# RWKV-7 recurrence of a hybrid decoder layer: the inverse of each 64-token chunk by five block doublings

### What is the reference?

```python
def step(state, inp):                       # per head, 64x64 state, 1024 tokens
    r_t, w_t, k_t, v_t, kk_t, a_t = inp
    sa = jnp.einsum('bhvk,bhk->bhv', state, -kk_t)
    state = (state * w_t[:, :, None, :] + sa[..., None] * (kk_t * a_t)[:, :, None, :]
             + v_t[..., None] * k_t[:, :, None, :])
    return state, jnp.einsum('bhvk,bhk->bhv', state, r_t)
_, y = lax.scan(step, state0, (tm(rh), tm(wh), tm(kh), tm(vh), tm(kk), tm(ah)))
```

### What does the change do?

The inverse (now `W`) starts from its 2-row blocks, taken from the raw product with one mask, and five merges (4, 8, 16, 32, 64) double the block. Each merge forms `N W` (16 small matmuls), masks it on the copy out of PSUM (`crossing`, DVE), meanwhile transposes `W` with four 128x128 transposes and copies it out (`turned`, ACT), multiplies the two (16 matmuls) and adds the result into `W` (`merge`, DVE). The powers, their ten half copies on ACT, the masks of 32 and 64 on GpSimd and the product of the triangle with the values (`p_mv`) go. Four operands are turned with 128x128 transposes instead of small matmuls. The state map and the addition are both built from `H` = W^T B: a further product and an add give the corrected keys (`outer_keys`, `keys_out`), and `addition` is one set of 16 matmuls, not two. The weight buffers loaded ahead go from 10 of 14 to 14 of 16.

```diff
@@ -80,14 +79,10 @@
     put("flag", core * OWN + p >= 31)
     s = p % C
     t = np.arange(C)[None, :]
-    b16 = s // 16 == t // 16
-    b32 = s // 32 == t // 32
-    put("u_d", (s < t) & b16)
-    put("l_64", (s > t) & ~b32)
-    put("u_lt", s < t)
+    for n in range(6):
+        put(f"l_{2 << n}", (s > t) & (s >> n != t >> n) & (s >> n + 1 == t >> n + 1))
+    put("l_lt", s > t)
     put("u_le", s <= t)
-    put("l_d", (s > t) & b16)
-    put("l_32", (s > t) & ~b16 & b32)
     put("ident64", s == t)
     put("scan", np.broadcast_to(np.arange(512) % C != 0, (P, 512)))
     put("eps", np.full((P, 1), RMS_EPS))
...
-KEPT = 14 * 1024
+KEPT = 16 * 1024
 LATE_AT = WORK - 6 * 512
@@ -1061,9 +1056,9 @@
-LAST_SLOTS = [("key", 0), ("key", 1), ("decay", 0), ("rate", 0), ("key", 2), ("decay", 1), ("rate", 1), ("key", 3),
-              ("decay", 2), ("rate", 2), ("decay", 3), ("rate", 3), ("turned", 0), ("turned", 1)]
-LAST_AHEAD = 10
+LAST_SLOTS = [("turned", 0), ("turned", 1), ("turned", 2), ("turned", 3), ("key", 0), ("key", 1), ("decay", 0), ("rate", 0),
+              ("key", 2), ("decay", 1), ("rate", 1), ("key", 3), ("decay", 2), ("rate", 2), ("decay", 3), ("rate", 3)]
+LAST_AHEAD = 14
...
+            def turned(it, n):
+                wait(f"p_t{n}", it)
+                copy(T_, whole(0), f"t{n}")
...
+            def keys_out(it):
+                wait("k_out", it)
+                wait("p_mh", it)
+                add(Kts[it % 2], Kts[it % 2], whole(6), "km_out")
...
+            def transition(it):
+                wait("dg", it)
+                wait("p_p", it)
+                for f in range(2):
+                    last_ = dve.tensor_tensor(by_side(part(eight(D8, it), f)), by_side(DGs[it % 2][f]),
+                                              sides(4)[:, :, 2 * f:2 * f + 2], ALU.add)
+                last_.then_inc(sem("pp"), 1)
...
+            def crossing(it, n):
+                wait(f"p_x{n}", it)
+                dve.tensor_tensor(by_side(X), sides(1), mask(f"l_{n}"), ALU.mult).then_inc(sem(f"x{n}"), 1)
+            def merge(it, n):
+                W = by_side(Ws[it % 2])
+                wait(f"p_z{n}", it)
+                add(W, W, sides(1), f"z{n}")
+            def first_w(it):
+                wait("p_lm", it)
+                dve.tensor_tensor(by_side(Ws[it % 2]), NEW_LM[:, :, :, 0, :], mask("l_2"), ALU.mult).then_inc(sem("l_out"), 1)
+            def first_m(it):
+                wait("p_lm", it)
+                dve.tensor_tensor(by_side(Ms[it % 2]), NEW_LM[:, :, :, 1, :], mask("l_lt"), ALU.mult).then_inc(sem("mt_out"), 1)
+            def unit_diagonal(it):
+                wait("l_out", it)
+                add(Ws[it % 2], Ws[it % 2], IDENT8, "w1")
...
@@ -1486,54 +1461,73 @@
             for it in range(-1, ITS + 1):
                 nx, pv, now, more = it + 1, it - 1, 0 <= it < ITS, it + 1 < ITS
                 removal(it, 0)
+                if now:
+                    crossing(it, 4)
                 if more:
                     running_decay(nx)
+                if now:
+                    merge(it, 4)
+                if pv >= 0:
+                    keys_out(pv)
+                removal(it, 1)
+                if now:
+                    crossing(it, 8)
+                if more:
                     keys(nx)
...
                 if pv >= 0:
...
+                    transition(pv)
+                if now:
+                    merge(it, 8)
+                if pv >= 0 and own(pv):
+                    own_wait("p_mhr", pv)
+                    add(RK, RK, MHR_OUT, "rkm")
+                    if now:
+                        readers(pv)
+                removal(it, 2, 3)
+                if now:
+                    crossing(it, 16)
                 if more:
                     shrunk(nx)
...
+                if now:
+                    merge(it, 16)
+                    scan(it, 0)
+                if more and own(nx):
+                    bonus_in(nx)
+                if now:
                     if it == NORM_AT:
                         wait("norm", MEAN_)
                         dve.scalar_tensor_tensor(NORM, MEAN, -1.0 / HD, NORM, ALU.mult, ALU.add).then_inc(sem("norm"), 1)
...
+                    scan(it, 1)
+                    crossing(it, 32)
+                if more:
+                    first_w(nx)
+                if now:
+                    scan(it, 2)
+                    merge(it, 32)
+                if more:
+                    first_m(nx)
+                if now:
                     scan(it, 3)
...
+                    crossing(it, 64)
+                if more:
...
+            def straight(out, lhs, rhs, done):
+                for i in range(8):
                     for c in range(2):
                         r = rows(c)
...
+                        last_ = pe.matmul(out[r, i], lhs[r, i], rhs[r, i], start=True, stop=True)
+                last_.then_inc(sem(done), 1)
             def crossed(out, lhs, rhs, done):
                 for m in range(4):
...
+            def turn(b, src, done):
+                for m in range(4):
+                    last_ = pe.transpose(PS[:, b, P * m:P * m + P], flat(src[:, 2 * m:2 * m + 2, :]), cst(A, "ident"))
+                last_.then_inc(sem(done), 1)
...
+            def merge_in(it, n):
+                W, N = Ws[it % 2], Ns[it % 2]
+                wait(BEFORE[n], it)
+                if n == 4:
+                    wait("nr", it)
+                    wait("h", it - 1)
+                    if it == 0:
+                        pe.wait_ge(sem("tanh"), 2 * ITS)
+                crossed(sides(1), N, W, f"p_x{n}")
+                turn(0, W, f"p_t{n}")
+            def merge_out(it, n):
+                wait(f"x{n}", it)
+                wait(f"t{n}", it)
+                crossed(sides(1), T_, X, f"p_z{n}")
+            def outer_keys(it):
+                M = Ms[it % 2]
+                wait("h", it)
+                wait("mt_out", it)
+                if it + 1 < ITS:
+                    for n in ("v_out", "k_out"):
+                        wait(n, it + 1)
+                    for n in ("rb_out", "rk_out", "bonus"):
+                        own_wait(n, it + 1)
+                straight(whole(6), M, H, "p_mh")
+                if own(it):
+                    own_wait("hr", it)
+                    own_wait("rk_out", it)
+                    for h in range(2):
+                        for c in range(2):
+                            r = rows(c)
+                            last_ = pe.matmul(MHR_OUT[r, h], M[r, 2 * OWN_M + h], HR[r, h], start=True, stop=True)
+                    last_.then_inc(sem("p_mhr"), 1)
+            def transition(it):
+                wait("a_out", it)
+                if it + 1 < ITS:
+                    for n in ("a_out", "b_out"):
+                        wait(n, it + 1)
+                if it == ITS - 1:
+                    wait("norm", ROOT_)
+                crossed(sides(4), Ats[it % 2], H, "p_p")
+            def addition(it):
+                wait("v_out", it)
+                wait("km_out", it)
+                wait("pp", it)
+                crossed(sides(4), Kts[it % 2], Vts[it % 2], "p_q")
+            def reading(it):
+                At, Vt = Ats[it % 2], Vts[it % 2]
+                own_wait("rkm", it)
+                for a, b in CORNERS:
+                    pe.matmul(corner(0)[rows(b), a], At[rows(a), 2 * OWN_M + b], HR[rows(a), b], start=True, stop=True)
+                for a, b in CORNERS:
+                    last_ = pe.matmul(corner(1)[rows(b), a], Vt[rows(a), 2 * OWN_M + b], RK[rows(a), b], start=True, stop=True)
+                last_.then_inc(sem("p_y0"), 1)
...
+            def next_n(it):
+                wait("bh", it)
+                wait("ah", it)
+                if it == 0:
+                    wait("normed", 3)
+                if it == 1:
+                    wait("normed", ITS - 1)
+                own_wait("r2", it - 2)
+                own_wait("y0", it - 2)
+                wait("km_out", it - 2)
+                crossed(sides(6), Bf, AR[:, 0], "p_n")
+            def next_lm(it):
+                wait("kh", it)
+                wait("qq", it - 2)
+                for m in range(4):
+                    for a, b in CORNERS:
+                        last_ = pe.matmul(NEW_LM[rows(b), a, m], AR[rows(a), 0, 2 * m + b], BK[rows(a), :, 2 * m + b],
+                                          start=True, stop=True)
+                last_.then_inc(sem("p_lm"), 1)
...
+            def outer_inverse(it):
+                W, Bt = Ws[it % 2], Bts[it % 2]
+                wait("b_out", it)
+                wait("z64", it)
+                straight(whole(0), W, Bt, "p_h")
+                if own(it):
+                    for n in ("rb_out", "rk_out", "bonus"):
+                        own_wait(n, it)
+                    if it + 1 < ITS:
+                        wait("k_out", it + 1)
+                    for h in range(2):
+                        for c in range(2):
```

(180 more changed lines are left out.)

301 lines of the change are left out of this document (76 added, 225 removed).

### What did one profiled run look like?

The page is one execution under the profiler, slowest core; times in us unless marked ns, Lnnn a source line. Parts: engine busy times, 40 slices in busy tenths (PEclk is TensorE's granted clock), DMA queues, the critical chain, the costliest instruction groups (busy, mean ns, idle before and its releaser), DMA issues. The chain is left out here.

```text
span 757.7 us, 20961 instructions; the slowest of 8 cores (747.5 to 757.7 us)
## 1 busy us (share of the span) xinstructions
PE 640.8 (85%) x9305; PEld 528.1 (70%) x9312; DVE 445.6 (59%) x667; ACT 318.0 (42%) x497; POOL 149.1 (20%) x115
## 2 busy tenths in 40 slices
PE   4999999997897969998877677686777748899997
PEld 3788788887864837775477677586667736678885
DVE  4751459372486344754975544545554359799995
ACT  5702201111276444432654334244333336487873
POOL 0212122241002010301654244233341000000000
PEclk9999999999999989999999999989988978999999
DMA  8411011024295600000010011012001019989991
GB/s 247 154 56 55 29 55 56 29 105 149 99 283 159 197 0 1 1 1 1 2 32 4 4 32 59 4 31 59 5 25 46 23 37 310 359 250 342 331 334 50
DMA packets 22553, 76.15 MB, mean 100 GB/s; under 512 B 2624, under 2 KB 3520, under 8 KB 22080
## 3 DMA queue, kind: packets, MB, share of 16 engines
q1 hardware_dynamic: 22320, 74.78, 30.6%
q10 hardware_dynamic: 144, 0.04, 0.0%
HBM read 73.24 MB, written 0.52 MB: 97 GB/s over the span
## 5 line engine op out<-in xcount | busy, mean ns | idle before, releaser
L334 PE MATMUL psum<-u,split 128*128 128x512 f32 (+1 forms) x248 | 93.2, 376 | 14.4 <-DVE u L389 11.0
L565 DVE TENSOR_TENSOR last_split<-kept,last_split 128x1024 fp32r<-128x1024 f32 x80 | 93.3, 1218 | 4.3 <-ACT last_split L560 4.3
L335 PE MATMUL psum<-u,split 128*128 128x512 f32 (+1 forms) x248 | 92.1, 371 | 0.0
L336 PE MATMUL psum<-u,split 128*128 128x512 f32 (+1 forms) x248 | 92.0, 371 | 0.0
L560 ACT ACTIVATE last_split<-kept 128x1024 fp32r<-128x1024 f32 x80 | 78.4, 1051 | 0.0
L265 POOL TENSOR_TENSOR split<-raw,split 128x1024 fp32r<-128x1024 f32 x16 | 40.4, 2526 | 132.7 <-ACT split L280 132.7
L280 ACT ACTIVATE split<-raw 128x1024 fp32r<-128x1024 f32 x16 | 17.0, 1060 | 117.8 <-PE psum L336 111.0
L334 PEld LDWEIGHTS psum<-u,split 128*128 128x128 f32 x248 | 47.2, 190 | 24.5 <-DVE u L389 11.5
L573 PE MATMUL psum<-last_split,own_split 128*128 128x512 f32 x144 | 58.3, 405 | 5.1 <-DVE own_split L2044 2.2
L1249 ACT ACTIVATE work<-psum 128x512 f32<-128x512 f32 (+1 forms) x60 | 36.6, 653 | 57.9 <-PE psum L1612 25.5
L1382 DVE TENSOR_TENSOR work<-work,psum 128x256 f32<-128x256 f32 (+1 forms) x64 | 30.5, 484 | 46.4 <-PE psum L1607 25.7
(11 more groups left out here) (300 smaller groups left out, 1387.5 us busy)
## 6 DMA issues: line engine op xcount, KB each, us to landing
kept<-w_last SPq DMA_DIRECT2D x80, 512.0 KB, 9.0
raw<-w_first SPq DMA_DIRECT2D x16, 512.0 KB, 3.2
raw<-w_own SPq DMA_DIRECT2D x12, 512.0 KB, 6.6
tiles_rk<-x SPq DMA_DIRECT2D x8, 512.0 KB, 11.5
attn_tiles<-w_own SPq DMA_DIRECT2D x6, 512.0 KB, 7.0
kept<-w SPq DMA_DIRECT2D x2, 1024.0 KB, 6.9
attn_tiles<-w_tok SPq DMA_DIRECT2D x1, 1120.0 KB, 8.9
tiles_rk<-w_own SPq DMA_DIRECT2D x2, 512.0 KB, 6.2
```

The costliest lines, as they stand in the source:

```text
L334: pe.matmul(out, W[:, s, 0, c, :], hi_of(U)[:, c, cols], start=c == 0, stop=False)
L335: pe.matmul(out, W[:, s, 0, c, :], lo_of(U)[:, c, cols], start=False, stop=False)
L336: last = pe.matmul(out, W[:, s, 1, c, :], hi_of(U)[:, c, cols], start=False, stop=c == KC - 1)
L565: dve.tensor_tensor(self.W[s][:, 1], self.raw[self.raw_slot(u)[0]], self.W[s][:, 0].bitcast(F32), ALU.subtract).then_inc(self.split[s], 1)
```

### How long did it take before?

| | |
|---|---|
| time, median of 3 | 759.3 us (757.77 to 762.08) |
| the profiled execution | 759.65 us, span of its slowest core 757.7 us |
| spans of the 8 cores | 747.5 to 757.7 us |
| PE busy | 640.8 us (85%) |
| DVE busy | 445.6 us (59%) |
| ACT busy | 318.0 us (42%) |
| POOL busy | 149.1 us (20%) |

### What did the forecast say?

With no engine full, the inverse's chain of handovers was taken to set the pace. Periods of 28.5 us would fall to about 26, eight giving 20 us, with the end's cost and weight buffers about cancelling: 740 us, range 725 to 757.

### What happened to the run time?

Run time went down by 1.3%.

The changed kernel takes 749.9 us (748.85 to 750.92) against 759.3 us (757.77 to 762.08), a ratio of 0.9871 with the interval 0.9832 to 0.9910: faster by 1.3%, about half of what was forecast. One more run of the kernel before, 798.25 us, fell in a slower state of the chip and is left out; all medians here are of fast runs. The profiled execution of the changed kernel has a span of 749.1 us, 8.6 us less.

The account below looks back on a forecast made before the run.

Parts of the forecast that it names:

- the chain of handovers: In the recurrence, the inverse passes from PE to a copy and back, stretched by in-order queued work; 28.5 us per period.
- TensorE's work hardly shrinks: In the recurrence, the turns of operands would take much of the PE time that dropping the powers gave back.
- price of a merge: Two products 0.69 each, transposes 0.53, copy 0.60, add 0.69: 3.2 us, or 3.8 with four handovers of some 0.15.
- where 26 was said: Period of one changed iteration: 20.6 us for merges, outer product and copy, plus in-order waits, scan steps and turned operands.
- the wait for the shrunk keys: In merge 16 of each iteration, the next product would wait for the shrunk keys, about 2 us.
- one period of 28.5 us: The old kernel's iteration, taken as the distance of two running decays, 463.04 to 491.53, and counted eight times.
- VectorE's busy time: DVE's work per iteration would rise to 17 to 18 us and still fit in.
- all eight periods would shrink alike: Each of the eight iterations would become 2.5 us shorter, together giving 20 us.
- wait for the state map: In merge 8, the addition stands ahead of the second product and needs the state map: about 2.3 us per iteration.
- the two key operations: DVE work in merge 8 ahead of the state map, 0.46 and 1.64 us, given as the reason for that wait.
- The longer end: At the end, keys, map and addition now follow one another, costing 1 to 2 us.
- The four more weight buffers: Loaded ahead for the output stage, where PE is nearly full; would give back about the 1 to 2 us lost at the end.

### Why was the prediction right in direction and wrong in size?

The main cause of the gain is the number of TensorE instructions. The prediction said that in the kernel before the chain of handovers sets the pace and that TensorE's work hardly shrinks. This is the step that failed. In the six middle iterations the old kernel passed 5324 matmul records in 181.9 us and TensorE stood idle 25.1 us for nothing that the profile names; 24.6 us of this ended 2.2 to 2.8 us after the start of a 16 KB packet of instructions. The change needs 3626 records for the same stretch. The idle time fell to 6.2 us and TensorE's busy time by 13.5 us, its other waits grew by 9.8, and together that is the 22.6 us by which the six iterations became shorter on the slowest core (15 to 19 us on the others).

Two changes of the old kernel show that this shortage was on its path. With five large spare matmuls per iteration in it, 20 us more of busy time in that stretch, the kernel took only 4.4 us more and the unnamed idle time fell to 7.1 us. With sets of 14 small ones instead, alike in time (0.94 against 1.02 us) but of 280 instructions an iteration instead of 20, it took 41 us more, with 24.9 us of that idle time. Its mean rate was 29.3, 29.2 and 29.0 records per microsecond in the three. Not all of the 41 us is supply: in the changed kernel, where the unnamed idle time was 7.5 us with the small ones and 9.0 with the large, the small ones also cost some 28 us more than the large, most of it in busy time at a lower clock.

The Trainium skill ("Runtime: NRT & Kernel Launch", Instruction fetch mechanics) says that instructions arrive in blocks of 256; the idle times 127 records with as many weight loads apart agree. It also calls the cost of crossing such a block mostly hidden; in this kernel it was not, by 25 us in 182.

The predicted price of a merge was close: 0.69, 0.66, 0.60 and 0.69 us at full clock, where 0.53 had been put down for the second; of the handovers, put down at 0.15 us each by estimate, the one from the transposes to the copy shows as 0.03. Iterations took 26.5 us on average where 26 was said, but that is partly luck. The 2 us for the wait for the shrunk keys were not there: the product that reads them waited at most 0.6 us. The half clock, which had no term, stood in their place. The saving per middle iteration was under-sized, 3.8 us against the 2.5 predicted, because one period of 28.5 us was taken for all; on the slowest core the old kernel's were 28.0 to 32.1, mean 30.3. That the handovers are on the path of the changed kernel held only in part: with one of five merges left out the six middle iterations took 3.1 us less each, of which 2.5 was TensorE's own time and 0.6 its waits. VectorE's busy time, forecast to rise to 17 to 18 us per iteration, stayed at 15.1.

What failed next is that all eight periods would shrink alike. Only six do. The last iteration grew from 22.2 to 29.3 us, as TensorE's clock fell to half (0.51 over 17 us) after it had stood idle 2.8 us, and nothing of a next iteration fills the gaps between the links; before, it kept the full clock. That idle time ended 2.3 us after a packet of instructions had started, so it was a shortage of instructions too. The eight cores bear the clock out: where it was 0.71 in this iteration they took 29.1 to 29.7 us, at 0.80 to 0.81 25.8 to 26.6, and before, at 1.00, 21.7 to 22.8. With one large spare matmul after each merge in the first and last iteration the last one ran at full clock and took 24.2 us, but the 2.8 us idle was also down to 0.3. "TensorE: Matmul & The Clock Gate" of the Trainium skill (Part 1, What's actually happening) says that the default is the throttled state and activity releases it; the trace agrees. The prediction had named no clock at all. The middle iterations pay for it too: a mean clock of 0.84 against 0.92.

The start costs 4.9 us more on the slowest core, which the sum left out. In the iteration ahead of the first inverse VectorE's shrunk keys, on which the first product waits, now stand behind two more sets of the preparation of keys and rates, and TensorE idles 6.7 us there. In the changed kernel VectorE starts them at 368.26 us and the product follows, at half clock (first two rows); in the kernel before it started them at 364.33 us (third row):

```profile
368.26 1.10 DVE L1372 SCALAR_TENSOR_TENSOR tiles_v<-kept,attn_tiles 128x512 f32<-128x512 f32 x1
369.47 1.13 PE L1582 MATMUL psum<-tiles_v,attn_tiles 64*64 64x64 f32 x32 [6.71 <-DVE tiles_v L1372]
```

```profile
364.33 1.54 DVE L1409 SCALAR_TENSOR_TENSOR tiles_v<-kept,attn_tiles 128x512 f32<-128x512 f32 x1
```

The order is not the whole of it. All eight cores of the changed kernel wait there, 6.7 to 7.6 us, but the stretch up to the first finished inverse took 46.6 and 47.0 us on the two cores with a mean clock of 0.89 in it, and 50.5 to 50.6 on the four at 0.79; before it was 45.3 to 46.5 at 0.96 to 0.98. So most of the 4.9 us goes with the clock after that wait. No run moved the order alone.

The wait for the state map, predicted at 2.3 us, is there with 2.1 us (12.6 us in six), but not for the reason given: the two key operations, put down at 0.46 and 1.64 us, took 0.48 and 0.69, and with both ahead of the mask the wait stayed, and the kernel took 751.3 us. VectorE has the same work to do before the map in either order, and the first key operation grew from 0.48 to 1.11 us beside GpSimd. The longer end, predicted at 1 to 2 us, measured 2.2. The four more weight buffers gave nothing: the output stage took 136.0 and 135.9 us.

Put together, on the slowest core: the six middle iterations gave 22.6 us where 15 had been put down for six periods, and the start, the last iteration and the end cost 14 us where a gain of 5 had been put down. So 740 us was 10 us too low.

### What carries over to other kernels?

Count the instructions of TensorE, not only its busy time: many 64x64 matmuls in a row can outrun their own supply, which shows as idle time with no releaser at even distances of instructions, just after a packet of the instruction queue. When work is taken from such an engine, look at what its new gaps do to its clock, above all in the first and last turn of a software pipeline, and take the price of an iteration from several of them. Spare matmuls of equal time, many small or one large, help to separate volume and supply, if the idle time and the clock of each run are read beside its time.

### What did the runs show of the hardware?

- In the kernel before, 26 of TensorE's 29 unnamed idle times over six iterations ended 2.2 to 2.8 us after the start of a 16 KB packet on the instruction queue.
- The old kernel's mean rate over six iterations stayed at 29.0 to 29.3 matmul records per microsecond with 0, 5 large and 70 small spare matmuls per iteration, at mean clocks of 0.92, 0.95 and 0.85.
- 30 spare large matmuls, most of them of 1.02 us, in six iterations made that stretch 1.9 us longer, 181.88 to 183.78.
- In the changed kernel the middle six had a mean clock of 0.94 with the large spare matmuls and of 0.78 with the sets of small ones, at the same places and of about the same length.
- Half clock turns a product of 16 small matmuls from 0.69 into 1.13 us.
- Products whose matmuls use only two of the four 64x64 quarters of the array (rows and columns of the same half) took 1.10 us at full clock, those that use all four 0.69:

```profile
433.32 1.10 PE L1575 MATMUL psum<-work,attn_tiles 64*64 64x64 f32 x32
```
